# Attention in a fused two-layer kernel: turned blocks and their values dealt out one by one between the items of scores

## The chip, the cores and the metric

The kernel runs on one core of a Trainium2 chip. The metric is the device time of one execution in microseconds. The kernel before takes 2568.95 us, the median of 3 runs (2567.42 to 2571.15).

## What is computed

`reference` is a first block (an RWKV-7 group, a sparse attention group with three branches, a memory group, an output product) and a second block (retention, convolution, and a mixture of 64 experts). The change lies in the attention of the first block alone:

```python
def per_block(qb):                      # 128 queries at a time, 4 heads of 64
    ...
    s_c = jnp.einsum('bqhd,bcd->bhqc', qn, k_cmp) * scale      # compressed: 63 keys
    p_c = masked_softmax(s_c, cmp_end[None, :] <= tq[:, None])
    o_c = jnp.einsum('bhqc,bcd->bqhd', p_c, v_cmp)
    ...
    s_s = jnp.einsum('bqhd,bqkd->bhqk', qr, kg) * scale        # selected: here all keys up to the query
    p_s = masked_softmax(s_s, (kpos <= tq[None, :, None])[:, None])
    o_s = jnp.einsum('bhqk,bqkd->bqhd', p_s, vg)
    ...                                                         # window: the last 512 keys
    o_w = jnp.einsum('bhqk,bkd->bqhd', p_w, vwb)
...
o = g[..., 0:1] * o_c + g[..., 1:2] * o_s + g[..., 2:3] * o_w
o = head_rms_norm(o, out_g.reshape(Hn, D))
...
s = jnp.einsum('bthd,bmhd->bhtm', q, mem_k) * (MEM_HEAD_DIM ** -0.5)   # memory: 256 keys
o = jnp.einsum('bhtm,bmhd->bthd', jax.nn.softmax(s), mem_v)
```

With 1024 positions there are 16 selection blocks and 16 are chosen, so the selected branch is plain causal attention.

## The kernel before

**Units, items, steps.** The attention is 32 units, numbered u = 0 to 31. Four units in a row make a group: S (selected, causal keys), M (memory), W (window), C (compressed). A group is for one pair of query blocks of 128 (J = 0 to 3) and one pair of heads. S and W units have two items of scores, one for each query block, and M and C units have one item for both, so a group has six items: S.0, S.1, M, W.0, W.1, C. I call what TensorE does from one item of scores up to the next a slot, and name it by its unit: 20.1 is the slot that begins with the second item of unit 20. From unit 16 on the S and W items have more than 512 keys and take two PSUM banks for each of the two heads.

**What happens to an item.** TensorE writes scores (`pe_scores`, products recorded at L222). VectorE reduces each row to its maximum (L1604, and L1608 to join two banks), head 0 and then head 1. ScalarE takes the exponentials out of PSUM (L1626), head 0 and then head 1, and with that frees the banks for a later item. The rings of PSUM banks are three banks for scores up to unit 15 and four from unit 16, two for turned blocks (4 and 5) and two for outputs (6 and 7).

**What happens to a block of keys.** A unit has 1 to 8 blocks of keys; over all units these are the 100 entries of `STEPS`. Step k is: TensorE turns the block's probabilities (`pe_turn`, L1698: four transposes of 128x128 for two query blocks and two heads, or two where only one query block sees these keys); one engine copies the result to SBUF (`evac_turn`: ScalarE at L232 for even k, VectorE at L1771 for odd k); TensorE multiplies it by the values (`pe_values`, L222: four matmuls, or their half). Once per unit TensorE turns the scales of its output (`pe_scale_rows`, L1705, two transposes), ScalarE copies them (`act_scale_rows`, L232, 128x256), and when the unit's last values are done VectorE multiplies the output by them (`dve_values`, L1749) and for W and C adds it to the sum (L1756). Once per group there is the square of the output (ScalarE, L1784) and the small products of the mean square (`pe_mean_square`, 128x2).

**What sets the order.** Each engine's program is written out by one loop over v = 0 to 35, and an engine runs its instructions in that order, waiting at semaphores. In slot v TensorE writes the scores of unit v and turns the blocks of unit v-2, in pairs: two blocks are turned, then the values of the pair before are multiplied.

```python
        def products(ms):
            for m in ms:
                for k in PAIRS[m]:
                    pe_turn(pe, k)
                if m:
                    for k in PAIRS[m - 1]:
                        pe_values(pe, k)
```

`turn_parts(v)` gives the pairs of unit v-2: half of them (rounded up) go behind the first item of unit v and the rest behind the second, or all behind the only item. `pe_scale_rows` of the next unit follows a unit's last values. On VectorE `dve_values(v-3)` runs in slot v behind the second head's row maxima. The last parts of the RWKV group's last pair (`tail3`) are woven into the first slots on all engines. At the end a stage barrier (`end_attention`) closes the attention on every engine.

Of the kernel before, what the change touches and what calls it, by code (L numbers as in the profile page):

```python
# [159 lines left out]
def program(nc, inp, out):  # L160
# [1505 lines left out]
    def blocks_with(u, kb):  # L1666
# [6 lines left out]
    PAIRS = [[k for k, (v, kb) in enumerate(STEPS) if v == u][n:n + 2] for u in range(NU)  # L1673
             for n in range(0, len(keys_blocks(u)), 2)]
    PAIRS_OF = [[m for m, p in enumerate(PAIRS) if STEPS[p[0]][0] == u] for u in range(NU)]

# [44 lines left out]
    def pe_values(pe, k):  # L1721
# [17 lines left out]
        if last_of_unit(k) and u + 1 < NU:  # L1739
            pe_scale_rows(pe, u + 1)  # L1740
# [106 lines left out]
    def turn_parts(v):  # L1847
        its = list(range(len(items(v)))) if v < NU else []
        ms = PAIRS_OF[v - 2] if 2 <= v < NU + 2 else []
        half = (len(ms) + 1) // 2 if len(its) == 2 else len(ms)  # L1850
        return its, ms[:half], ms[half:]

    NV = NU + 4

    def pe_attention(pe):
# [9 lines left out]
        def products(ms):  # L1865
            for m in ms:
                for k in PAIRS[m]:
                    pe_turn(pe, k)
                if m:
                    for k in PAIRS[m - 1]:  # L1870
                        pe_values(pe, k)
                else:
                    pe_scale_rows(pe, 0)

        for v in range(NV):
            its, ms0, ms1 = turn_parts(v)
            if its:
                pe_scores(pe, v, 0)
            next(tail3, None)
            if group_at(v, 7) is not None:  # L1880
                pe_mean_square(pe, group_at(v, 7))
            products(ms0)
            if len(its) == 2:
                pe_scores(pe, v, 1)
            next(tail3, None)
            products(ms1)
            if v == NU + 2:
                for k in PAIRS[-1]:
                    pe_values(pe, k)
        pe_norm_rows(pe)  # L1890

    def evac_pairs(eng, which, ms):
        for m in ms:
            for k in PAIRS[m]:
                evac_turn(eng, which, k)

    def dve_attention(dve):
        tail3 = dve_tail(dve, NP - 1)
        for v in range(NV):
            its, ms0, ms1 = turn_parts(v)  # L1900
            if its:
                dve_scores(dve, v, 0, (0,))
            if group_at(v, 7) is not None:
                dve_gate(dve, group_at(v, 7))
                dve_mean_square(dve, group_at(v, 7))
            evac_pairs(dve, 1, ms0[:1])
            if its:
                dve_scores(dve, v, 0, (1,))
# [1665 lines left out]
```

## Time and profile before

| | |
|---|---|
| median of 3 runs | 2568.95 us (2567.42 to 2571.15) |
| the profiled execution, its own time | 2565.65 us |
| its span | 2563.8 us |
| busy: TensorE, its weight loads, VectorE, ScalarE, GpSimd | 2325.4, 1480.5, 809.7, 539.3, 563.3 us |
| mean granted TensorE clock | 0.957 of full |
| L222, all matmuls of that helper | 14681 in 1593.7 us |
| L1626, exponentials | 160 in 76.8 us |
| L1604, row maxima | 128 in 62.4 us |
| L1698, transposes of blocks | 360, first at 697.4 us, last at 905.0 us |

Busy time is the sum over an engine's instructions, and TensorE's ends are modelled, so differences between starts say more than durations do. The idle time of an engine is put down to what ended it. Between the span (first to last instruction) and the execution's own time lie 1.85 us. The attention lies from about 691 us to about 913 us of the span.

### The profile page before, as it was taken

To read this page: it belongs to the slowest core of one execution; us is meant where nothing else is said; L and a number is where in the kernel's file an instruction comes from. 1 tells how busy PE (TensorE), PEld (TensorE's weight loads), DVE (VectorE), ACT (ScalarE), POOL (GpSimd) and SP (SyncE) were. 2 spreads that over 40 slices of the span, in tenths; PEclk is the share of its full clock that TensorE was granted. 3 is DMA by queue.
4 is the path that set the end of the run, shared out by engine and by line. 5 is a ranking of instruction groups with operands and counts; after the bars stand their busy time and mean duration, and the time that the engine had idled before them with its cause. 6 is when DMAs were issued, how large, how long until landed. Compare 5 with 4: busy or idle time off the path is not lost.

```text
span 2563.8 us, 42089 instructions
## 1 busy us (share of the span) xinstructions
PE 2325.4 (91%) x18337; PEld 1480.5 (58%) x18337; DVE 809.7 (32%) x1748; ACT 539.3 (21%) x1127; POOL 563.3 (22%) x418
## 2 busy tenths in 40 slices
PE   8999987888788999999999997998889999888887
PEld 7888776667555554788888553433334444444342
DVE  4111315663556633322223343212122111111115
ACT  4111213342355522211111342000000000000002
POOL 5333433331110013423322011111111111111110
PEclk9999999998889999999999998999999999999999
DMA  5223110003110021211111528999999999999997
GB/s 196 88 91 131 74 75 28 12 28 116 60 67 1 1 91 66 82 42 58 58 48 66 219 79 329 429 430 429 429 420 427 429 430 428 430 428 429 430 429 296
DMA packets 73950, 538.40 MB, mean 210 GB/s; under 512 B 14153, under 2 KB 16457, under 8 KB 48033
## 3 DMA queue, kind: packets, MB, share of 16 engines
q1 hardware_dynamic: 58464, 507.54, 48.1%
q0 software_dynamic: 10240, 16.82, 1.7%
q10 hardware_dynamic: 5056, 11.28, 1.5%
q8 instruction: 147, 2.41, 0.4%
q14 instruction: 43, 0.34, 0.0%
HBM read 502.55 MB, written 43.52 MB: 213 GB/s over the span
## 4 chain that ended last, share of the span: by engine, by line
PE 71%; DMA 16%; DVE 6%; issue 3%; ACT 3%; POOL 0%; POOLq 0%; DVEq 0%; SPq 0%; ACTq 0%
PE banks L222 44%; DMA arena<-in_wg 15%; PE banks L227 8%; PE banks L229 8%; PE banks L228 8%; PE banks L1698 2%; ACT arena L1626 1%; ACT arena L232 1%; PE banks L2988 1%; DMA arena<-spill 1%; DVE arena L1604 1%; DVE arena L1131 0%; DVE arena L3292 0%; DVE arena L838 0%; PE banks L1705 0%
## 5 line engine op out<-in xcount | busy, mean ns | idle before, releaser
L222 PE MATMUL banks<-arena 64*64 64x64 f32 (+11 forms) x14681 | 1593.7, 352 | 171.2 <-DMA arena<-in_wg 51.1
L222 PEld LDWEIGHTS banks<-arena 64*64 64x64 f32 (+4 forms) x14681 | 874.4, 153 | 823.8 <-issue 718.9
L232 ACT ACTIVATE arena<-banks 128x512 f32<-128x512 f32 (+5 forms) x349 | 194.2, 566 | 945.1 <-PE banks L222 555.2
L2982 POOL DMA_INDIRECT yb<-arena x64 | 65.0, 1016 | 787.0 <-DVE arena L3102 766.2
L3102 DVE TENSOR_SCALAR arena<-banks,arena 128x512 f32<-128x512 f32 x64 | 48.0, 751 | 501.0 <-PE banks L222 501.0
L227 PE MATMUL banks<-h1h,w2s 128*128 128x512 f32 x448 | 177.9, 397 | 1.7 <-DVE h1l L2039 1.7
L228 PE MATMUL banks<-h1l,w2s 128*128 128x512 f32 x448 | 175.8, 392 | 0.0
L229 PE MATMUL banks<-h1h,w2s 128*128 128x512 f32 x448 | 175.6, 392 | 0.0
L227 PE MATMUL banks<-hh,wlo 128*128 128x512 f32 x432 | 172.5, 399 | 0.0
L229 PE MATMUL banks<-hh,wlo 128*128 128x512 f32 x432 | 171.1, 396 | 0.0
L228 PE MATMUL banks<-hl,wlo 128*128 128x512 f32 x432 | 169.8, 393 | 0.0
L3094 ACT ACTIVATE arena<-banks 128x256 f32<-128x256 f32 x64 | 24.6, 384 | 534.2 <-PE banks L222 534.2
L2185 POOL TENSOR_TENSOR w2s<-arena,w2s 128x1024 fp32r<-128x1024 f32 x28 | 70.3, 2512 | 186.7 <-DVE w2s L2176 186.7
L3127 DVE COPY arena<-banks 128x512 f32<-128x512 f32 x64 | 44.3, 692 | 188.3 <-PE banks L222 188.3
L227 PEld LDWEIGHTS banks<-h1h,w2s 128*128 128x128 f32 x448 | 85.3, 191 | 19.1 <-issue 1.9
L229 PEld LDWEIGHTS banks<-h1h,w2s 128*128 128x128 f32 x448 | 84.9, 190 | 18.1
L228 PEld LDWEIGHTS banks<-h1l,w2s 128*128 128x128 f32 x448 | 85.0, 190 | 17.1
L229 PEld LDWEIGHTS banks<-hh,wlo 128*128 128x128 f32 x432 | 81.3, 188 | 20.2
L227 PEld LDWEIGHTS banks<-hh,wlo 128*128 128x128 f32 x432 | 81.0, 188 | 20.2 <-issue 1.9
L228 PEld LDWEIGHTS banks<-hl,wlo 128*128 128x128 f32 x432 | 81.0, 187 | 20.2 <-issue 0.2
L1626 ACT ACTIVATE arena<-banks,arena 128x256 f32<-128x256 f32 (+4 forms) x160 | 76.8, 488 | 12.9 <-DVE arena L1604 10.8
L1604 DVE TENSOR_REDUCE arena<-banks 128x1 f32<-128x512 f32 (+5 forms) x128 | 62.4, 510 | 54.2 <-PE banks L222 53.8
(261 smaller groups left out, 1718.7 us busy)
## 6 DMA issues: line engine op xcount, KB each, us to landing
arena<-in_wg SPq DMA_DIRECT2D x64, 2048.0 KB, 31.5
arena<-in_wd SPq DMA_DIRECT2D x64, 2048.0 KB, 29.9
arena<-in_wu SPq DMA_DIRECT2D x63, 2048.0 KB, 25.3
arena<-in_w SPq DMA_DIRECT2D x55, 512.0 KB, 3.4
spill<-arena SPq DMA_DIRECT2D x27, 512.0 KB, 2.6
arena<-spill SPq DMA_DIRECT2D x27, 512.0 KB, 5.5
arena<-in_wo SPq DMA_DIRECT2D x16, 512.0 KB, 7.1
arena<-yb SPq DMA_DIRECT2D x8, 1024.0 KB, 12.9
```

Source lines behind the costliest of these rows:

```text
L222: return pe.e.matmul(o, l, r, start=start, stop=stop)
L227: pe.e.matmul(o, lh, rh, start=start, stop=False)
L228: pe.e.matmul(o, lh, rl, start=False, stop=False)
L229: return pe.e.matmul(o, ll, rh, start=False, stop=stop)
L232: return act.e.activation(o, i, ACT.Copy)
L1604: dve.e.tensor_reduce(o, i, AX.X, ALU.max, negate=True).then_inc(s("row_max").sem, 1)
L1626: t = act.e.activation(Pb[br][:, h, jj, 512 * x:512 * x + n], i, ACT.Exp, bias=mx[:, u % 4, 0, c:c + 1], accum_out=rs[:, u % 4, x, c:c + 1])
L1698: t = pe.e.transpose(b.t[0:n, c * 128:(c + 1) * 128], Pb[br][:, h, j_, at:at + n], ident)
L2185: pool.e.tensor_tensor(wl[:, 1, :, :], w2r[n % 2][:, :, :], wl[:, 0, :, :].bitcast(F32), ALU.subtract).then_inc(s("w2_low").sem, 1)
L2982: return pool.e.indirect_dma_start(yb, bass.IndirectOffsetOnAxis(ap=six[:, col:col + 1].bitcast(U32), axis=0), src[:, :], None, bounds_che ...
L3102: dve.e.tensor_scalar(ys[e % 2][:, :], u.t[:, :], gat[:, e:e + 1], None, ALU.mult).then_inc(u.free.sem, 1)
L3127: dve.e.tensor_copy(four(Gs[1][:, :]), rows_of_wd(u.t[:, :])).then_inc(u.free.sem, 1)
```

## The change

`PAIRS` and `turn_parts` are gone. `SLOTS` says which steps each slot takes: the S unit's steps go over the two W slots and the C slot of the same group, and the steps of M, W and C over the two S slots and the M slot of the next group. Values lie two steps behind: turn k, then values k-2. The scale rows of a unit are turned between a turned block and the values behind it. VectorE and ScalarE walk the same lists, and `dve_values` runs behind the step that holds the unit's last values.

```diff
+    SLOTS = {(v, it): range(0) for v in range(NU + 6) for it in range(1 if v % 2 else 2)}
+    for _u in range(0, NU, 4):
+        _n = FIRST[_u + 1] - FIRST[_u]
+        _a = -(-_n // 3)
+        _b = -(-(_n - _a) // 2)
+        SLOTS[_u + 2, 0], SLOTS[_u + 2, 1], SLOTS[_u + 3, 0] = cut(FIRST[_u], (_a, _b, _n - _a - _b))
+        _n = FIRST[_u + 4] - FIRST[_u + 1]
+        _a, _b = 4 if _n >= 7 else 2, min(2, _n // 3)
+        SLOTS[_u + 4, 0], SLOTS[_u + 4, 1], SLOTS[_u + 5, 0] = cut(FIRST[_u + 1], (_a, _n - _a - _b, _b))
+
+    ROWS_AT = {(FIRST[u] if u == 0 else min(FIRST[u] + 1, max(FIRST[u], FIRST[u - 1] + 3))): u for u in range(NU)}
+    DONE_AT = {FIRST[u + 1] + 1: u for u in range(NU)}
...
-        if last_of_unit(k) and u + 1 < NU:
-            pe_scale_rows(pe, u + 1)
...
-            products(ms0)
-            if len(its) == 2:
-                pe_scores(pe, v, 1)
-            next(tail3, None)
-            products(ms1)
+        for v in range(NV):
+            for it in range(1 if v % 2 else 2):
+                if v < NU:
+                    pe_scores(pe, v, it)
+                next(tail3, None)
+                if it == 0 and group_at(v, 7) is not None:
+                    pe_mean_square(pe, group_at(v, 7))
+                for k in SLOTS[v, it]:
                     pe_turn(pe, k)
+                    if k in ROWS_AT:
+                        pe_scale_rows(pe, ROWS_AT[k])
+                    if k >= 2:
+                        pe_values(pe, k - 2)
...
+    def dve_step(dve, k):
+        evac_turn(dve, 1, k)
+        if k in DONE_AT:
+            dve_values(dve, DONE_AT[k])
+
+    def act_step(act, k):
+        evac_turn(act, 0, k)
+        if k in ROWS_AT:
+            act_scale_rows(act, ROWS_AT[k])
...
+                if v < NU:
+                    dve_scores(dve, v, it, (0,))
...
+                for k in steps[:1]:
+                    dve_step(dve, k)
+                if v < NU:
+                    dve_scores(dve, v, it, (1,))
                 next(tail3, None)
+                if it == 0 and 1 <= v <= NU:
+                    dve_scale(dve, v - 1)
+                for k in steps[1:]:
+                    dve_step(dve, k)
...
+                for k in steps[:1]:
+                    evac_turn(act, 0, k)
+                if v < NU:
+                    act_scores(act, v, it, (0,))
+                for k in steps[:1]:
+                    if k in ROWS_AT:
+                        act_scale_rows(act, ROWS_AT[k])
+                for k in steps[1:3]:
+                    act_step(act, k)
+                if v < NU:
+                    act_scores(act, v, it, (1,))
                 next(tail3, None)
+                for k in steps[3:]:
+                    act_step(act, k)
```

From unit 16 on the steps of the slots S.0, S.1, M, W.0, W.1, C are, before and now:

| group | before | now |
|---|---|---|
| units 16 to 19 | 2, 2, 1, 4, 2, 2 | 4, 1, 2, 2, 2, 2 |
| units 20 to 23 | 4, 2, 1, 4, 2, 2 | 4, 3, 2, 2, 2, 2 |
| units 24 to 27 | 4, 2, 1, 4, 4, 2 | 4, 3, 2, 3, 3, 2 |
| units 28 to 31 | 4, 2, 1, 4, 4, 2 | 4, 3, 2, 3, 3, 2 |

Behind the last scores 7 steps are left before, and 9 now. No transpose, product, copy or wait is added or removed: the same instructions stand in another order on TensorE, VectorE and ScalarE, and those of GpSimd and SyncE stay where they were.

The first place is TensorE in slot 20.1, behind its scores; the last two rows of each piece are the scores of unit 21 (M). Before:

```order
L1698 MATMUL banks<-arena 128x128 [waits bank4_free]
L1698 MATMUL banks<-arena 128x128 x3
L1698 MATMUL banks<-arena 128x128 [waits bank5_free]
L1698 MATMUL banks<-arena 128x128
L222 MATMUL banks<-arena 64x256 x4
L222 MATMUL banks<-arena 128x256 [waits bank1_free,bank0_free]
L222 MATMUL banks<-arena 128x256 x3
```

Now:

```order
L1715 MATMUL banks<-arena 128x128 [waits bank4_free]
L1715 MATMUL banks<-arena 128x128 x3
L222 MATMUL banks<-arena 64x256 [waits TT_first]
L222 MATMUL banks<-arena 64x256
L1715 MATMUL banks<-arena 128x128 [waits bank5_free]
L1715 MATMUL banks<-arena 128x128 x3
L222 MATMUL banks<-arena 64x128 x2
L1715 MATMUL banks<-arena 128x128 [waits bank4_free]
L1715 MATMUL banks<-arena 128x128 x3
L222 MATMUL banks<-arena 64x256 x2
L222 MATMUL banks<-arena 128x256 [waits bank1_free,bank0_free]
L222 MATMUL banks<-arena 128x256 x3
```

Two steps in two runs of equal work have become three steps in six runs.

The second place is ScalarE in the same slot, between the scale rows (128x256 copy) and the exponentials of unit 21. The copies L232 are of turned blocks 46 and 48. Before:

```order
L232 ACTIVATE arena<-banks 128x512 [waits values,bank4_full] x2
L1626 ACTIVATE arena<-banks,arena 128x512 [waits row_max]
L1626 ACTIVATE arena<-banks,arena 128x256
L1626 ACTIVATE arena<-banks,arena 128x512 [waits row_max]
L1626 ACTIVATE arena<-banks,arena 128x256
```

Now:

```order
L232 ACTIVATE arena<-banks 128x512 [waits values,bank4_full]
L1626 ACTIVATE arena<-banks,arena 128x512 [waits row_max]
L1626 ACTIVATE arena<-banks,arena 128x256
L232 ACTIVATE arena<-banks 128x512 [waits values,bank4_full]
L1626 ACTIVATE arena<-banks,arena 128x512 [waits row_max]
L1626 ACTIVATE arena<-banks,arena 128x256
```

The copy of block 48 has moved from ahead of both heads' exponentials to between them.

The third place is VectorE in slot 22.0 (first item of a W unit), from head 0's row maxima to head 1's. Before:

```order
L1604 TENSOR_REDUCE arena<-banks 128x1 [waits bank2_full]
L1604 TENSOR_REDUCE arena<-banks 128x1 [waits bank0_full]
L1608 TENSOR_TENSOR arena<-arena 128x1 [waits row_max]
L1771 COPY arena<-banks 128x512 [waits values,bank5_full]
L1604 TENSOR_REDUCE arena<-banks 128x1 [waits bank3_full]
```

Now:

```order
L1604 TENSOR_REDUCE arena<-banks 128x1 [waits bank2_full]
L1604 TENSOR_REDUCE arena<-banks 128x1 [waits bank0_full]
L1608 TENSOR_TENSOR arena<-arena 128x1 [waits row_max]
L1786 COPY arena<-banks 128x512 [waits values,bank5_full]
L1764 TENSOR_TENSOR arena<-banks,arena 128x256 [waits bank6_full,TT_first]
L1771 TENSOR_TENSOR arena<-arena 128x256 [waits bank6_free]
L1604 TENSOR_REDUCE arena<-banks 128x1 [waits bank3_full]
```

The output of unit 18 is now scaled and summed between the two heads' row maxima; before it stood behind them.

## Rows read from the trace of the kernel before

**Rows 1.** Busy time by stretch: stretch, length, engines, TensorE's clock, DMA share, GB/s.

```profile
697.00:752.00 55.00, 46.91 (x397) 32.10 (x396) 28.26 (x86) 30.15 (x93) 7.51 (x10) 0.85 0.01 1
780.00:908.00 128.00, 113.23 (x923) 72.07 (x922) 82.25 (x214) 75.10 (x253) 11.04 (x18) 0.98 0.00 1
908.00:1474.00 566.00, 556.43 (x2481) 407.95 (x2482) 173.20 (x329) 108.50 (x196) 154.77 (x79) 0.98 0.24 83
```

**Rows 2.** Waits of TensorE from 697 to 908 us: total, times, longest.

```profile
PE banks L222 <- ACT arena L1626: 20.0, 23, 2.7
```

**Rows 3.** Waits of the DMA queue on SyncE.

```profile
SPq L1997 <- DVEq L237: 164.4, 1, 164.4
```

**Rows 4.** TensorE in order of time, slots 20.1 to 22.0: start, length, operation, [idle before].

```profile
815.80 0.87 PE L1698 MATMUL banks<-arena 128*128 128x128 f32 x6
816.61 1.08 PE L222 MATMUL banks<-arena 128*64 128x256 f32 x8
819.22 1.14 PE L222 MATMUL banks<-arena 64*128 64x256 f32 x8 [1.53 <-ACT arena L1626]
820.28 0.65 PE L1698 MATMUL banks<-arena 128*63 128x128 f32 x4
820.87 0.87 PE L222 MATMUL banks<-arena 128*64 128x256 f32 x8
821.67 0.44 PE L1705 MATMUL banks<-arena 128*128 128x128 f32 x2
...
823.78 0.60 PE L222 MATMUL banks<-arena 64*128 64x128 f32 x8 [0.51 <-ACT arena L1626]
824.32 1.09 PE L1698 MATMUL banks<-arena 128*128 128x128 f32 x8
```

**Rows 5.** VectorE in order of time, slot 20.1: head 0's maxima to head 1's.

```profile
815.36 1.02 DVE L1604 TENSOR_REDUCE arena<-banks 128x1 f32<-128x512 f32 x2 [1.16 <-PE banks L222]
816.42 0.16 DVE L1608 TENSOR_TENSOR arena<-arena 128x1 f32<-128x1 f32 x1
816.72 0.42 DVE L1771 COPY arena<-banks 128x256 f32<-128x256 f32 x1
817.06 1.01 DVE L1604 TENSOR_REDUCE arena<-banks 128x1 f32<-128x512 f32 x2
```

**Rows 6.** ScalarE in slot 20.1: head 1's first exponentials.

```profile
818.30 0.69 ACT L1626 ACTIVATE arena<-banks,arena 128x512 f32<-128x512 f32 x1
```

**Rows 7.** TensorE in order of time, runs of transposes and of values.

```profile
825.34 0.65 PE L222 MATMUL banks<-arena 63*64 63x256 f32 x4
825.92 0.44 PE L1705 MATMUL banks<-arena 128*128 128x128 f32 x2
...
902.87 0.87 PE L1698 MATMUL banks<-arena 128*128 128x128 f32 x6
903.68 1.08 PE L222 MATMUL banks<-arena 128*64 128x256 f32 x8
904.69 0.65 PE L1698 MATMUL banks<-arena 128*63 128x128 f32 x4
905.27 0.87 PE L222 MATMUL banks<-arena 128*64 128x256 f32 x8
```

**Rows 8.** VectorE in slot 22.0: a copy, then an output scaled and summed.

```profile
825.01 0.69 DVE L1771 COPY arena<-banks 128x512 f32<-128x512 f32 x1
...
826.61 0.42 DVE L1749 TENSOR_TENSOR arena<-banks,arena 128x256 f32<-128x256 f32 x1
827.07 0.42 DVE L1756 TENSOR_TENSOR arena<-arena 128x256 f32<-128x256 f32 x1
```

**Rows 9.** TensorE's longest wait in the attention, in order of time.

```profile
720.10 2.06 PE L222 MATMUL banks<-arena 64*128 64x256 f32 x16 [2.72 <-ACT arena L1626]
```

**Rows 10.** Busy time in stretches of 3 us around that wait.

```profile
717.00:720.00 3.00, 0.38 (x4) 0.14 (x2) 1.25 (x6) 2.97 (x6) 0.61 (x1) 1.00 0.00 0
720.00:723.00 3.00, 2.35 (x20) 1.72 (x22) 1.02 (x4) 1.58 (x8) 0.00 (x0) 0.50 0.00 0
```

More of the change, by code:

```diff
@@ L1671, in program, with cut @@
     STEPS = [(u, kb) for u in range(NU) for kb in keys_blocks(u)]
-    PAIRS = [[k for k, (v, kb) in enumerate(STEPS) if v == u][n:n + 2] for u in range(NU)
-             for n in range(0, len(keys_blocks(u)), 2)]
-    PAIRS_OF = [[m for m, p in enumerate(PAIRS) if STEPS[p[0]][0] == u] for u in range(NU)]
+    FIRST = [[k for k, (v, _) in enumerate(STEPS) if v == u][0] for u in range(NU)] + [len(STEPS)]
+    def cut(first, sizes):
+        at = [first + sum(sizes[:n]) for n in range(len(sizes) + 1)]
+        return [range(a, b) for a, b in zip(at, at[1:])]
+    SLOTS = {(v, it): range(0) for v in range(NU + 6) for it in range(1 if v % 2 else 2)}
[9 more added lines that the diff above has]
+    DONE_AT = {FIRST[u + 1] + 1: u for u in range(NU)}
+    assert len(ROWS_AT) == len(DONE_AT) == NU and sum(map(len, SLOTS.values())) == len(STEPS)
     def last_of_unit(k):
@@ L1843, in act_norm_rows @@
         act.e.activation(nm[:, :, :], nm[:, :, :], ACT.Sqrt).then_inc(s("o_root").sem, 1)
[L1847 to L1851, printed above, removed]
     NV = NU + 4
@@ L1899, in dve_attention @@
         for v in range(NV):
[L1900 to L1908, printed above, removed]
[L1909 to L1921 removed]
+            for it in range(1 if v % 2 else 2):
+                steps = SLOTS[v, it]
+                if v < NU:
+                    dve_scores(dve, v, it, (0,))
+                if it == 0 and group_at(v, 7) is not None:
+                    dve_gate(dve, group_at(v, 7))
+                    dve_mean_square(dve, group_at(v, 7))
+                for k in steps[:1]:
+                    dve_step(dve, k)
+                if v < NU:
+                    dve_scores(dve, v, it, (1,))
+                next(tail3, None)
+                if it == 0 and 1 <= v <= NU:
+                    dve_scale(dve, v - 1)
+                for k in steps[1:]:
+                    dve_step(dve, k)
+            if v % 2:
                 next(tail3, None)
[L1923 removed]
+            if v == NU + 2:
+                for u in (NU - 2, NU - 1):
+                    if FIRST[u + 1] + 1 >= len(STEPS):
+                        dve_values(dve, u)
             if v == 0:
```

55 lines of the change are left out of this document (6 added, 49 removed).

## The prediction

> **What bounds the kernel now.** I read the busy time by stretch first. Between 697 and 908 us TensorE is the busiest engine by far: in the longest quiet stretch, 780 to 908 us, it is busy for 113.2 of 128 us, VectorE for 82.3 and ScalarE for 75.1 [rows 1]. The waits come next. TensorE waited 20.0 us in all for ScalarE's exponentials, in 23 waits [rows 2]: it wants to write the next scores into banks that still hold the ones before. That is the whole sum that better cover could bring back, 0.8% of the run. Then I asked whether time in this stage reaches the end. SyncE's first load of the next stage stood 164.4 us behind the barrier at the end of the attention [rows 3], and the stage after it keeps TensorE busy 556 of 566 us [rows 1], so it gives nothing back. A microsecond here is a microsecond of the run.
>
> Last comes the order of time in one slot, 20.1 [rows 4 to 6]. Its scores end at 815.80. Head 0's maxima and their joining take until 816.58, VectorE copies a turned block from 816.72, head 1's maxima run from 817.06 to 818.07, head 1's first exponential from 818.30 to 818.99, and the next scores start at 819.22. So the slot lasts 3.42 us whatever TensorE does in it, and its two steps cover all but 1.53. A slot lasts as long as the longer of two things: TensorE's own steps (its work), and this way through VectorE and ScalarE (its chain).
>
> **TensorE's price of a step.** A run of eight transposes lasts 1.02 us to the next start (824.32 to 825.34), one of six 0.81, one of four 0.58 [rows 4, 7]. Each transpose is about 0.107, and a run costs 0.15 above that. Values of two full blocks last 1.01 (903.68 to 904.69), of one block 0.58 (825.34 to 825.92) [rows 7]: 0.43 a block and again 0.15 a run. The scale rows last 0.36 behind values (821.67 to the next scores is 2 x 0.107 + 0.15). So a change between transposes and values costs TensorE 0.15 us. In pairs a step costs 0.43 + 0.43 + 0.15 = 1.01 us, singly 1.16.
>
> Counted in the program's order, the attention has 178 such runs before and 250 now: from slot 16.0 to 31 they go from 103 to 152, behind the last scores from 10 to 19, and the other 14 lie in the first half. The scale rows now lie beside a turned block and no longer open a run, which is in this count. 72 runs x 0.15 = 10.8 us of new work for TensorE. What of it lies in slots that wait for their chain is free, what lies in slots bound by their work is paid. The price has bounds: scale rows and transposes that follow each other have the same shape and show no more than about 0.06 between them, so 0.06 x 72 = 4.3 us is one end; a gain from it I exclude, as no product goes away. The other end is 0.17 (0.81 - 0.64 in the run of six), 12.2 us. I take 0.15, which four rows agree on.
>
> The Trainium skill ("TensorE: Matmul & The Clock Gate", Step-by-step: what each phase is for) says that TensorE's queue pulls the next weight load ahead of the matmul that runs. By that rule a change of run would be free and the 10.8 us fall to nothing. The rows above show 0.15 us a run in this kernel, so I keep that, and the rule stands as the second rival.
>
> **The slots from 16.0 on.** Take units 20 to 23, whose slots hold 4, 2, 1, 4, 2, 2 steps before and 4, 3, 2, 2, 2, 2 now.
> - 20.0: bound by work. 3.84 us before by the prices above (0.79 + 1.01 + 0.27 + 0.98 + 0.79 for its five runs), and four more runs make it about 4.6: +0.7.
> - 20.1: three steps are 3.3 us of work. The chain grows: ScalarE's copy of block 48 now stands between the two heads' exponentials, and block 48 is turned 2.1 us behind the scores (1.16 + 0.94). A copy starts 0.69 behind the start of its transposes (824.32 to 825.01) [rows 4, 8], so it runs from 2.8 to 3.3, and the exponential with its sum ends at 4.0, against 3.42: +0.6. The third step does not shorten the slot, since the copy of it has become its chain.
> - 21: 3.50 before (820.28 to 823.78, bound by the wait of 0.51) [rows 4]. Two steps fill the wait; VectorE's copy between its maxima adds a little: +0.2.
> - 22.0: 4.0 before, by work. Two steps fewer are 2.3 us of work, but the chain is now 4.05: head 0's maxima end 0.7 behind the scores, a copy takes it to 1.3, then unit 18's output is scaled and summed for 0.85 (two operations of 0.42) [rows 8], head 1's maxima end at 3.3 and the exponential at 4.0. Nothing is gained: 0.
> - 22.1 and 23: two steps each, before and now, and hardly another chain; the scale rows have left 23: -0.1.
>
> That is +1.3 us (0.7 + 0.6 + 0.2 - 0.1, rounded). The same count for units 16 to 19 gives +1.0 (16.0 takes two more steps and its wait fills, 16.1 has one step in a chain of 3.5 and waits over 2, 18.0 changes from work to chain). Units 24 to 27 give +0.3 (24.1 has its copy early, 26.1 loses a step that bound it). Units 28 to 31 give +1.3. Sum +4.0.
>
> **Behind the last scores.** Nine steps where there were seven, none with a chain to hide in: two steps of 0.86 and ten changes of 0.15, +3.2 us. The two steps came from the front: slots 2 to 11 hold 18 steps where they held 20, -1.7.
>
> **The slots up to 15.** Units 12 to 15 hold eleven steps either way: 4, 1, 2, 2, 1, 1 for 2, 2, 1, 2, 2, 2. The four-step slot costs 1.5 us more, the others end by their chain of about 2 us (one bank: maxima, then one exponential) and give back most: +0.7. In 6.1 and 10.1 the finished output of the C unit now waits, on VectorE, for TensorE's values ahead of a head's maxima. Queued behind it are those maxima, the exponentials, ScalarE's square, and TensorE's mean-square products, which now find one step or none ahead of them. In 10.1 that is about 3.8 us for the square to be ready (maxima, a head's exponentials, the other's, the square at 0.6 or so each, and the steps between) against 2.0 of TensorE's work; of the 1.8 I count +1.4, as such waits are there already in part; in 6.1 I take +1.1. I choose these with least ground: between nothing and 2 us each.
>
> **Sum.** 4.0 + 3.2 - 1.7 + 0.7 + 1.4 + 1.1 = +8.7 us. The profiled execution took 2565.65, so it would take 2574.4. The median of the runs is 3.3 above it, and on that the forecast is 2577.6; I put 2577. With every copy and output on time and the chains at 3.0 us the slots from 16.0 on come out 4 us faster and not 4 slower; with 0.17 for a run and chains 0.3 longer in ten slots the sum is about +13.
>
> **Rivals.**
> 1. *The cover works: faster.* The waits of 1.5 to 2 us sit behind the second items, where three steps now stand for two in three groups of four. If the copy between the exponentials doesn't hold up the second head (its block turned sooner than I reckon, or ScalarE late anyhow), 20.1, 24.1 and 28.1 end by work at 3.3 and not by chain. For it speaks that ScalarE is idle for 53 of 128 us [rows 1]; against it, that W.0 had four steps and no wait to speak of, and now has two or three. It decides if W.0's chain is under 3.0. Time: -4.5 from 16.0 on, and -1.5 in the rest, 2563.
> 2. *Runs cost nothing where they are new.* Then the 5.5 us of the sum that are changes of run in work-bound slots (4 x 0.6 in S.0, 1.5 in the end, some 1.6 elsewhere) go, and +3 is left: 2572, no measurable change. For it speaks that fresh waits could take some of them in.
> 3. *TensorE's clock.* At 717 to 720 us TensorE was busy 0.38 of 3 us, behind a wait of 2.72, and the granted clock was 0.50 in the stretch after, 1.2 of 2.4 GHz [rows 9, 10]. That wait comes from ScalarE's table loads and stays. A slot such as 6.1 or 16.1, whose wait grows to 2 us and more, can call up another such stretch, in which each microsecond of work takes two: for a stretch of 10 us +5, and 2582. The Trainium skill ("TensorE: Matmul & The Clock Gate", HAM oscillation) has the same: work behind an idle gap starts cold. But the stretch with the wait of 1.53 at 819.22 has a clock of 0.98 all the same [rows 1, 4].
>
> **How the numbers follow.** My forecast has 0.45, the first rival 0.21, the second 0.24, the third 0.10. Within 0.2% (5.1 us, about what a measurement of this kernel can tell from none) is 2563.8 to 2574.1. Slower by more takes the forecast (0.45, less a little of its low end) and the third: 0.52. Same takes most of the second and the edges of its neighbours: 0.27. Faster takes the first: 0.21. The range goes from 2561 to 2589: from just past the first rival to the forecast with the high prices and a stretch of half clock in it. The forecast's own range is 2573 to 2584.
>
> **What would show it.** The span from the first transpose to the last (697.4 to 905.0) should grow by about 8 us. The start-to-start of a step's transposes and values should be 0.58 and 0.58. TensorE's waits for exponentials should stay near 20 us, but sit at 16.1, 18.0 and 22.0; slot 20.1 should last 4.0 and 22.0 4.05. If the waits fall below 12 us, the first rival holds. If the single runs last under 0.50 each, the second does. A clock of 0.50 in stretches where it was 1.00 is the third.

## The result, and the profile after it

The kernel after takes 2586.39 us (median of 4 runs, 2582.54 to 2589.36), the kernel before 2569.55 beside it (4 runs). The ratio is 1.0066, with a 95% interval of 1.0054 to 1.0078. It is slower by 16.8 us; the forecast was about 8. The profiled execution of after took 2587.5 us, so it stands for the median.

Busy time by stretch comes first. The columns are those of [rows 1]. The stretches are cut at the same slots in both kernels: first transposes to slot 10, slots 10 to 15, the slots from 16.0 to the scores of unit 31, and what lies behind those. Before:

```profile
697.00:741.00 44.00, 36.84 (x316) 25.93 (x316) 20.94 (x70) 24.45 (x77) 4.29 (x7) 0.85 0.00 1
741.00:780.00 39.00, 35.66 (x294) 22.69 (x290) 25.92 (x57) 22.79 (x71) 6.04 (x7) 0.94 0.29 109
780.00:895.00 115.00, 101.07 (x815) 63.84 (x816) 75.18 (x196) 69.88 (x235) 9.81 (x16) 0.98 0.00 1
895.00:905.00 10.00, 10.00 (x95) 7.25 (x92) 5.34 (x14) 4.83 (x18) 1.23 (x2) 1.00 0.01 2
```

After:

```profile
699.00:745.00 46.00, 38.78 (x278) 23.94 (x276) 19.20 (x66) 20.93 (x69) 4.29 (x7) 0.68 0.01 1
745.00:790.00 45.00, 39.01 (x310) 23.55 (x310) 26.95 (x60) 25.90 (x75) 6.21 (x8) 0.96 0.24 94
790.00:916.00 126.00, 114.15 (x822) 64.53 (x820) 75.69 (x195) 71.17 (x238) 9.65 (x16) 0.93 0.00 1
916.00:930.00 14.00, 13.55 (x110) 8.22 (x110) 6.20 (x16) 5.47 (x20) 1.23 (x2) 1.00 0.01 1
```

VectorE's and ScalarE's work hardly changed, TensorE's busy time and length grew, and the clock fell in two places: from 0.85 to 0.68 in the first stretch and from 0.98 to 0.93 in the third. From the first transposes to the last the stage lasts 230.1 us where it lasted 207.7, which is 22.4 more. That is more than the 16.8 of the runs, and at least a part of that is chance: the profiled run of before was 3.3 us under the median of its runs. Behind the stage nothing changed: from its end to the end of the span it is 1658.7 us before and 1656.1 after.

The waits of TensorE in the stage, total, times and longest, against [rows 2], and the next stage's first load against [rows 3]:

```profile
PE banks L222 <- ACT arena L1626: 17.7, 18, 2.9
PE banks L1722 <- DVE arena L1764: 0.8, 3, 0.3
SPq L2002 <- DVEq L237: 181.1, 1, 181.1
```

So TensorE did not wait more for the exponentials than before (20.0). The load stood 181.1 us behind the barrier, so the stage still ends later by each microsecond that is lost in it.

The steps themselves, in TensorE's order of time (start, length, operation, idle before). First slots 20.0 to 22.0, which answer to [rows 4]:

```profile
825.40 0.66 PE L1715 MATMUL banks<-arena 128*128 128x128 f32 x4
...
831.69 0.65 PE L1715 MATMUL banks<-arena 128*128 128x128 f32 x4
832.27 0.65 PE L222 MATMUL banks<-arena 128*64 128x256 f32 x4
832.85 0.66 PE L1715 MATMUL banks<-arena 128*128 128x128 f32 x4
...
835.91 1.14 PE L222 MATMUL banks<-arena 64*128 64x256 f32 x8 [0.86 <-ACT arena L1626]
836.98 0.44 PE L1715 MATMUL banks<-arena 128*128 128x128 f32 x2
...
841.21 0.65 PE L1715 MATMUL banks<-arena 128*128 128x128 f32 x4
...
845.40 1.63 PE L222 MATMUL banks<-arena 64*128 64x512 f32 x16 [1.35 <-ACT arena L1626]
```

A step's transposes and its values last 0.58 and 0.58 from start to start (831.69, 832.27, 832.85). Slot 20.0 lasts from 825.40 to the end of its work at 830.08, 4.68 us (forecast 4.6); 20.1 lasts 4.22 with a wait of 0.86 (forecast 4.0); 22.0 lasts 4.19 with a wait of 1.35 (forecast 4.05). ScalarE in 20.1 shows why the third step shortened nothing:

```profile
832.87 0.68 ACT L1626 ACTIVATE arena<-banks,arena 128x512 f32<-128x512 f32 x1
834.50 0.60 ACT L232 ACTIVATE arena<-banks 128x512 f32<-128x512 f32 x1 [0.40 <-PE banks L1715]
835.00 0.68 ACT L1626 ACTIVATE arena<-banks,arena 128x512 f32<-128x512 f32 x1
```

The copy of block 48 (L232) waited for its transposes and started 2.81 us behind the scores, between the two heads' exponentials. VectorE in 22.0, against [rows 8]:

```profile
841.60 0.16 DVE L1608 TENSOR_TENSOR arena<-arena 128x1 f32<-128x1 f32 x1
841.90 0.69 DVE L1786 COPY arena<-banks 128x512 f32<-128x512 f32 x1
842.51 0.41 DVE L1764 TENSOR_TENSOR arena<-banks,arena 128x256 f32<-128x256 f32 x1
843.02 0.43 DVE L1771 TENSOR_TENSOR arena<-arena 128x256 f32<-128x256 f32 x1
843.37 0.88 DVE L1604 TENSOR_REDUCE arena<-banks 128x1 f32<-128x512 f32 x2
```

Between head 0's joined maximum (841.60) and head 1's maxima (843.37) lie a copy and an output: 1.77 us, in which no score moves on.

Last the clock, in stretches of 3 us as in [rows 10]. After:

```profile
702.00:705.00 3.00, 3.00 (x28) 2.07 (x28) 1.09 (x3) 0.66 (x4) 0.00 (x0) 0.50 0.02 5
708.00:711.00 3.00, 3.00 (x22) 1.66 (x18) 0.93 (x5) 0.89 (x3) 0.00 (x0) 0.50 0.00 0
723.00:726.00 3.00, 1.24 (x14) 0.99 (x16) 0.78 (x5) 2.23 (x6) 0.61 (x1) 0.88 0.00 0
726.00:729.00 3.00, 3.00 (x26) 1.79 (x22) 0.56 (x2) 1.11 (x4) 0.00 (x0) 0.50 0.00 0
```

and the stretch of before that answers to the first of these:

```profile
702.00:705.00 3.00, 3.00 (x40) 2.18 (x35) 1.40 (x6) 1.19 (x5) 0.00 (x0) 1.00 0.00 0
```

In these 3 us TensorE was busy throughout in both, with 28 matmuls at 0.50 after and 40 at 1.00 before. They are not the same piece of work, as the stage of after began 2.0 us later. Between the first two rows of after, and ahead of them, TensorE also waited, at the same half clock:

```profile
696.00:699.00 3.00, 1.89 (x22) 1.46 (x22) 1.63 (x8) 1.94 (x8) 0.61 (x1) 0.50 0.00 0
705.00:708.00 3.00, 2.45 (x32) 2.03 (x32) 1.63 (x10) 1.85 (x10) 0.61 (x1) 0.50 0.01 3
```

Followed this way from the first transposes to the last, TensorE stood at half clock (1.2 of 2.4 GHz) for 22.6 us before and for 49.8 after. The first stretch lasts 20.5 us from 691, where it lasted 10.2 from 689 (both begin ahead of the first transposes), the second 17 us from 725 where it lasted 10 from 720, and four of 3 to 7 us follow where there were three of 3.

**Where the 22.4 us went.** A us at half clock does about half a us of work (in before the eight transposes at 726.16 took 1.88 us to the next start, where such a run takes 1.02 at full clock), so each is counted as 0.5 of loss. That is an upper bound where TensorE waited in it, as it did for parts of the first stretch.

| part of the stage | longer by | of it half clock | rest, at full clock | forecast |
|---|---|---|---|---|
| first scores to 16.0 (88.6, now 97.3) | 8.7 | 7.8 (15.5 us more) | 0.9 | 1.5 |
| 16.0 to the scores of 31 (115.3, now 125.8) | 10.5 | 5.8 (11.6 us more) | 4.7 | 4.0 |
| behind them | 3.2 | 0 | 3.2 | 3.2 |
| sum | 22.4 | 13.6 | 8.8 | 8.7 |

The sum of work and chains came out as forecast. As much again and half is the clock's, which the forecast had left to a rival. This split is of one execution of after; how far it is the program's is for the experiments.

### The profile page after: what moved, and what is told of

Read it like the earlier page. It is cut to its first block, busy times and chain, and to the rows that moved or that the text cites. A ratio compares the mean times of both kernels' runs of the same rounds, so it can differ in the third digit from the quotient of the medians.

```text
span 2585.6 us, 42089 instructions
## 1 busy us (share of the span) xinstructions
PE 2350.0 (91%) x18337; PEld 1485.3 (57%) x18337; DVE 809.6 (31%) x1748; ACT 540.9 (21%) x1127; POOL 563.2 (22%) x418
## 4 chain that ended last, share of the span: by engine, by line
PE 72%; DMA 16%; DVE 6%; issue 3%; ACT 3%; POOL 0%; POOLq 0%; DVEq 0%; SPq 0%; ACTq 0%
PE banks L222 45%; DMA arena<-in_wg 15%; PE banks L227 8%; PE banks L229 8%; PE banks L228 8%; PE banks L1715 2%; ACT arena L232 1%; PE banks L2993 1%; ACT arena L1626 1%; DMA arena<-spill 0%; DVE arena L1604 0%; DVE arena L1131 0%; DVE arena L3297 0%; DVE arena L3287 0%; DVE arena L1151 0%
## 5 line engine op out<-in xcount | busy, mean ns | idle before, releaser
L222 PE MATMUL banks<-arena 64*64 64x64 f32 (+11 forms) x14681 | 1616.8, 354 | 171.2 <-DMA arena<-in_wg 52.5
L232 ACT ACTIVATE arena<-banks 128x512 f32<-128x512 f32 (+5 forms) x349 | 193.1, 566 | 930.1 <-PE banks L222 553.2
```

The source lines that it names most:

```text
L222: return pe.e.matmul(o, l, r, start=start, stop=stop)
L232: return act.e.activation(o, i, ACT.Copy)
```

## The experiments

The experiments ask this: does the time go by the number of runs (changes between transposes and values), by the grown chains on VectorE and ScalarE, or by the clock; and if the clock, does it hang on the front of the attention or on waits. In the table "stage" is from the first transposes to the last in the profile. "At full clock" is the stage less half of its half-clock time. "Waits" are those for exponentials and all of TensorE's. "Runs" are counted in one way for all kernels, in the program's order; by it before has 172 and after 241 where the forecast counted 178 and 250, so the difference is 69 and not 72. Before was run again beside each group of kernels, with medians from 2569.16 to 2572.56 us, so kernels are compared by their ratios, or by how far they lie over the before beside them (after: 16.8 us). The profiles are one for each kernel but before; the stage of one profile and the median of the runs need not agree.

| kernel | runs of TensorE | stage | half clock | at full clock | waits | ratio to before, 95% |
|---|---|---|---|---|---|---|
| before | 172 | 207.7 | 22.6 | 196.4 | 20.0 / 24.3 | 1 |
| after | 241 | 230.1 | 49.8 | 205.2 | 17.7 / 25.0 | 1.0066 [1.0054, 1.0078] |
| before, singly | 248 | 240.2 | 49.9 | 215.3 | 23.8 / 32.6 | 1.0113 [1.0093, 1.0134] |
| after, in pairs | 204 | 228.7 | 53.2 | 202.1 | 17.1 / 28.1 | 1.0072 [1.0051, 1.0093] |
| after, old slots | 238 | 221.0 | 36.4 | 202.8 | 14.3 / 21.3 | 1.0019 [1.0001, 1.0037] |
| old slots, pairs | 182 | 222.5 | 39.6 | 202.7 | 18.4 / 29.8 | 1.0042 [1.0024, 1.0061] |
| after, nothing between heads | 241 | 224.1 | 43.2 | 202.5 | 10.7 / 22.3 | 1.0042 [1.0029, 1.0056] |
| after, old front | - | 220.0 | 29.5 | 205.3 | 15.5 / 22.2 | 1.0052 [1.0035, 1.0069] |
| before, singly in front | 192 | 213.5 | 26.0 | 200.5 | 21.6 / 26.2 | 1.0036 [1.0024, 1.0049] |
| before, filled | 172 | 207.4 | 19.1 | 197.9 | 13.3 / 17.7 | 0.9984 [0.9974, 0.9994] |
| before, filled in front too | 172 | 204.0 | 12.1 | 198.0 | 11.1 / 15.2 | 0.998 [0.9968, 0.9992] |
| after, filled | 241 | 228.1 | 43.1 | 206.6 | 11.8 / 19.0 | 1.0052 [1.0034, 1.007] |
| after, filled in front too | 241 | 225.5 | 36.3 | 207.4 | 9.0 / 16.6 | 1.006 [1.0043, 1.0077] |

**Before once more.** A second profile of before shows what a repeat of the same program does to the clock of the stage.

> The kernel before, for a second profile. All theories: 2565 to 2576. Theory B wants the half clock in the attention of this second profile well under the 51 us of the changed kernel; if it is near 45 here too, the 23.6 us of the first profile were luck and the clock is no part of the change.

It took 2568.54 us. The stage as one stretch, in the first profile and then in this one:

```profile
697.40:905.10 207.70, 183.26 (x1508) 119.51 (x1506) 127.20 (x334) 121.95 (x399) 21.38 (x32) 0.95 0.06 22
```

```profile
699.80:907.50 207.70, 183.26 (x1508) 119.50 (x1506) 127.18 (x334) 121.95 (x399) 21.34 (x32) 0.95 0.06 22
```

The length is the same, TensorE's busy time too, and the half-clock time is 22.6 us in both. So here the clock repeated with the program; the last experiment shows a case in which it did so less well. What differs between the two executions (2.3 us of span) lies outside the stage.

**Before, singly.** TensorE alone takes values singly behind single transposes; the slots, the distance and all other engines stay as before.

```
             for m in ms:
+                late = list(PAIRS[m - 1]) if m else []
                 for k in PAIRS[m]:
                     pe_turn(pe, k)
-                if m:
-                    for k in PAIRS[m - 1]:
-                        pe_values(pe, k)
...
+                    if late:
+                        pe_values(pe, late.pop(0))
+                for k in late:
+                    pe_values(pe, k)
...
```

> The kernel before, with one thing of the change: TensorE multiplies the values of a block right behind each turned block, inside the same slots and pairs. VectorE and ScalarE keep the order of before. TensorE has 248 runs of equal work in the attention where it had 172. Theory A (a change between transposes and values costs 0.15 us, and that is the change's main cost): 76 x 0.15 = 11.4 us of work, some 4 of it hidden in slots that wait anyway, so 2577, with half clock near the 29 us of before. Theory B (work in single blocks keeps TensorE less active and lets its clock fall for longer, which is where the other half of the 17 us comes from): over 2582, with 50 us or more of half clock in the attention. Theory C (the steps per slot and the order of the other engines are the cause, singles cost nothing): 2570.

2600.92 us, 28.4 over the before beside it, where after itself is 16.8 over. Its stage:

```profile
698.60:938.80 240.20, 206.96 (x1508) 122.22 (x1506) 127.30 (x334) 122.47 (x399) 21.37 (x32) 0.90 0.05 19
```

It is longer than before's by 32.5 us. The parts add up to about that: 13.6 by the clock, 11.4 by 76 runs of 0.15, and some 8 by waits, of which TensorE now has 32.6 us in all where it had 24.3. The work of TensorE is the same products in another order. So dealing them out singly is enough to bring down both speed and clock. After loses less with nearly as many runs; whether the longer distance or the other engines' orders do that was not run apart.

**Before, singly in the front.** The same up to slot 15 only (`... if m and v < 16 else []`), 20 runs more.

> The kernel before, with values singly behind turned blocks (as e1) only in the slots up to 15; from 16 on in pairs as before. 192 runs against 172: 3 us of work. e1 lost 28 us with 76 runs. If the loss goes by the run (A, with its share of the clock), this is a quarter of it: 2577 to 2579. If the front, where the half clock of the changed kernel is longest (37 of 51 us before 745 us), is where singles hurt through the clock (B), more than half is here: 2583 to 2588, with half clock in the attention of 35 us or more against 24. If the front is harmless: 2573.

2577.0 us, 1.0036. The stage grows by 5.8 us: 3.0 for 20 runs, 1.7 by the clock (26.0 against 22.6), the rest waits. The front is not special: 20 of 76 runs bring about a fifth of the loss in the profiled stage (5.8 of 32.5) and a little over a quarter in the runs (7.8 of 28.4). Single values alone don't bring the stretches of 20 and 17 us of half clock that after has in this part.

**After, in pairs.** TensorE takes the change's own slots two steps at a time.

```
-                for k in SLOTS[v, it]:
-                    pe_turn(pe, k)
-                    if k in ROWS_AT:
-                        pe_scale_rows(pe, ROWS_AT[k])
-                    if k >= 2:
-                        pe_values(pe, k - 2)
+                steps = list(SLOTS[v, it])
+                for n in range(0, len(steps), 2):
+                    for k in steps[n:n + 2]:
+                        pe_turn(pe, k)
+                    for k in steps[n:n + 2]:
+                        if k in ROWS_AT:
+                            pe_scale_rows(pe, ROWS_AT[k])
+                        if k >= 2:
+                            pe_values(pe, k - 2)
```

> The changed kernel, but in each slot TensorE turns two blocks and then multiplies the values of two (where the slot has two left). Steps per slot, VectorE and ScalarE are as changed. 204 runs where the changed kernel has 241. Theory A: 37 x 0.15 = 5.6 us less work, 2581 to 2583. Theory B: the clock recovers as well, the attention's half clock goes from 57 us back towards 30, 2570 to 2574. Theory C: 2586, as the changed kernel.

2589.88 us, 17.3 over the before beside it: no faster. 37 runs fewer are 5.6 us of work, but at full clock the stage is only 3.1 shorter, and the clock took about half of that back (53.2). Its waits in the stage:

```profile
PE banks L222 <- ACT arena L1626: 17.1, 17, 2.9
PE banks L1722 <- DVE arena L1764: 4.1, 6, 0.7
```

The second row was 0.8 in after: VectorE is ordered for single steps, so it empties a bank of outputs (L1764) later than values in pairs want it.

**After, old slots.** The change with the steps laid to the slots as before: unit v-2 in slot v, the pairs' larger half in item 0.

```
+    SLOTS = {key: range(0) for key in SLOTS}
+    for _u in range(NU):
+        _n = FIRST[_u + 1] - FIRST[_u]
+        _v = _u + 2
+        _h = _n if _v % 2 or _v >= NU else min(_n, 2 * (((_n + 1) // 2 + 1) // 2))
+        SLOTS[_v, 0] = range(FIRST[_u], FIRST[_u] + _h)
+        if not _v % 2:
+            SLOTS[_v, 1] = range(FIRST[_u] + _h, FIRST[_u] + _n)
```

> The changed kernel, singly, with the steps per slot of before (unit v-2 in slot v). TensorE has 238 runs. Theory A: only the part of the loss that comes from singles stays, 2577 to 2580. Theory B (singles): the half clock stays near 57 us and the time near 2583 to 2586. Theory C (steps per slot): 2570 to 2573, half clock near 30 us.

2576.71 us (10 runs), 4.2 over the before beside it, so the table of slots costs some twelve of the 16.8 us. Its runs spread more than others, from 2566.2 to 2584.4. The stage:

```profile
694.00:915.00 221.00, 199.57 (x1508) 117.33 (x1507) 126.68 (x333) 122.81 (x399) 21.35 (x32) 0.92 0.06 20
```

At full clock it is 2.4 shorter than after's, and it has 13.4 us less half clock, which is 6.7. The longest wait for exponentials fell from 2.9 to 1.8 us. The stage is still 13.3 us longer than before's in the profiles, three times what the runs show, so profiles of single executions do not give the size of such a difference.

**Old slots and pairs.** Both edits together.

> The changed kernel's order on VectorE and ScalarE (outputs scaled right behind the step that ends a unit, copies between the exponentials), with the steps per slot of before and TensorE in pairs: 182 runs where e3 has 238 and before 172. Theory A: 56 x 0.15 = 8.4 us less work than e3 (2576.7), part of it lost to outputs that come late: 2569 to 2572, so the same as before. If it lands at 2576 again, pairs give nothing back when the other engines follow the single order, as e2 against the changed kernel.

2582.34 us, 11.0 over the before beside it, where the old slots with single steps are 4.2 over; their intervals overlap. It is no faster for its 56 runs less, which are 8.4 us of work. Its waits:

```profile
PE banks L222 <- ACT arena L1626: 18.4, 22, 2.1
PE banks L1731 <- DVE arena L1773: 4.8, 7, 0.7
```

Again it is the late outputs, and 4 us more for exponentials: TensorE's waits grew from 21.3 to 29.8 us in all, and at full clock the stages are 202.7 and 202.8. So in two kernels a pair on TensorE saved nothing while VectorE and ScalarE kept the order for single steps.

**After, nothing between the heads' scores.** VectorE scales outputs behind head 1's maxima, ScalarE copies behind head 1's exponentials.

```
                 for k in steps[:1]:
-                    dve_step(dve, k)
+                    evac_turn(dve, 1, k)
                 if v < NU:
                     dve_scores(dve, v, it, (1,))
+                for k in steps[:1]:
+                    if k in DONE_AT:
+                        dve_values(dve, DONE_AT[k])
...
-                for k in steps[1:3]:
-                    act_step(act, k)
                 if v < NU:
...
-                for k in steps[3:]:
+                for k in steps[1:]:
                     act_step(act, k)
```

> The changed kernel, with VectorE's scaling of a finished output behind the maxima of both heads, and ScalarE's copies of the second and later blocks behind the exponentials of both heads. The prediction put 0.6 us on slot 20.1 and its like for the copy in the middle, and the chain of 4.05 in W.0 on the scaling in the middle. If that is so, the chains fall to about 3.3 in five to eight slots: 4 to 6 us faster than the changed kernel, 2581. If ScalarE and VectorE are late for another reason: 2586. Theory B has the clock as the larger part, so at most 3 us come back unless the half clock goes too.

2582.67 us, 10.1 over the before beside it where after is 16.8 over; the two intervals just touch. The waits:

```profile
PE banks L222 <- ACT arena L1626: 10.7, 10, 2.9
PE banks L1722 <- DVE arena L1764: 4.6, 5, 1.3
```

The waits for exponentials fell by 7.0 us, and those in 20.1 and 22.0 are gone, as forecast. More than half of it (3.8) came back as a wait for outputs, now that they are scaled later. All of TensorE's waits together fell by 2.7 us, which is what the stage lost at full clock (205.2 to 202.5); 6.6 us less half clock give the other 3.3.

**Filling the waits.** Four kernels test the clock by itself: TensorE gets products that nobody reads where it would have waited. They are idle products of 128x256 (two matmuls each in the records), into a bank that is free.

```
+    def pe_fill(pe, k, n):
+        w = ps["turn", *STEPS[k]]
+        pe.wait_ge(w.free, w.v)
+        for _ in range(n):
+            mm(pe, w.t[:, 0:256], ident, con[:, 0:256], True, True)
```

Before, with two of them in each of seven slots with long waits, 14 in all:

> The kernel before with two idle products more (128x256) at the end of the slots 16.0, 16.1, 20.1, 24.1, 28.1, 18.1 and 22.1, where TensorE waited 1.4 to 2.05 us: 7 x 1.0 us, all inside the waits. Theory B: half clock falls by 5 us or more and the time by 2 to 4 us. Rival: same time as before, since the waits cover the work and the clock is set by something else.

2567.64 us, ratio 0.9984: with 14 products more it is faster than before, by little, with an interval that ends under 1. Half-clock time is 19.1 us for 22.6, waits for exponentials are 13.3 for 20.0. From 780 us on, where the products are, the 4.9 us of half clock are all gone. But in the profile the stage is only 0.3 us shorter, so where the 3.7 us of the runs lie is not shown.

The same and five more in slot 6.0, ahead of the wait of [rows 9]:

> e6 (before with two idle products in each of seven long waits from 780 us on), and five more idle products of 128x256 in slot 6.0 of the front, where TensorE waits 2.72 us at 717 to 720 us ahead of 10 us of half clock. Theory B: the stretch of half clock from 721 to 731 us goes or shrinks by half, and with it 2 to 5 us of time: 2563 to 2565. Rival: the half clock there comes from the slot's light work and not from the wait, and stays; then 2567 to 2568, as e6.

2563.82 us, 0.998, the fastest of all. Its stage, and then the 3-us stretches of [rows 10]:

```profile
696.80:900.80 204.00, 188.54 (x1545) 123.43 (x1544) 127.32 (x334) 121.84 (x399) 21.34 (x32) 0.97 0.06 22
...
717.00:720.00 3.00, 3.00 (x18) 2.19 (x16) 1.98 (x7) 2.97 (x4) 0.61 (x1) 1.00 0.00 0
720.00:723.00 3.00, 1.65 (x22) 1.11 (x22) 1.01 (x4) 2.19 (x10) 0.00 (x0) 1.00 0.00 0
```

and TensorE there:

```profile
717.95 2.32 PE L222 MATMUL banks<-arena 128*128 128x256 f32 x10
720.83 1.19 PE L222 MATMUL banks<-arena 64*128 64x256 f32 x16 [0.55 <-ACT arena L1626]
```

The wait of 2.72 us is 0.55, the clock stays 1.00 where it was 0.50, and the same 16 matmuls last 1.19 us instead of 2.06. The stage is shorter by 3.7 us though TensorE is busy 5.3 longer. So half clock behind that wait cost time, and cover for the wait removed it.

After, with eleven of them from slot 16.0 on (one in each even slot of two or three steps), and then with five more in 6.0:

> The changed kernel with one idle product more (128x256, its result overwritten by the next transposes) at the end of each slot of an S or W unit from unit 16 on that holds two or three steps: 11 products of 0.43 us and 0.15 for the run. They fill part of the waits for exponentials. Theory B (the clock falls because TensorE waits in these slots): half clock from 790 us on goes from 17 us towards 5 and the time falls or stays although work is added: 2580 to 2585. Rival (the half clock has nothing to do with these waits): half clock stays near 260 us in the whole run, and the time is 2586 to 2590, up by what the fill doesn't hide.

> e5 (the changed kernel with eleven idle products from 790 us on) and five more idle products in slot 6.0, where the changed kernel waits 2.89 us at 722 to 725 us ahead of 17 us of half clock. Theory B: that stretch shrinks by 5 us or more and the time comes down by 3 to 8 us against e5 (2585.8): 2578 to 2583. Rival: no change, 2586.

2585.76 us and 2584.61 us, 14.4 and 15.5 over the before beside them where after is 16.8 over: their intervals and that of after overlap, so no gain is shown. The profiled stages are 2.0 and 4.6 us shorter, with 43.1 and 36.3 us of half clock for 49.8. The 13.5 us less in the last are worth 6.8, half of the clock's 13.6, but at full clock the stage is 2.2 longer; a third is left in the profile, and what reaches the median is smaller still. The first long stretch stayed: in the last kernel the clock is 0.50 from 693 to 708 us and 0.55 from there to 711.

**After, old front.** The old slots up to 15, the change's own from 16.0 on. Slot 16.0 takes only those of its steps that the old slots have not done.

> The changed kernel (singly, its order on VectorE and ScalarE) with the steps per slot of before in the slots up to 15 and its own from 16 on. e3, with the old steps everywhere, took 2576.7 against the changed kernel's 2586.4. If the ten microseconds between them sit in the front, where the changed kernel leaves slots with no step or one and has 37 of its 51 us of half clock: 2577 to 2580. If they sit in the slots from 16 on (chains of W.0 and S.1, waits of up to 2.2 us): 2583 to 2586. Half each: 2581.

2583.36 us (4 runs, 2581.3 to 2587.2), 3.0 less than after. The stage:

```profile
701.00:921.00 220.00, 197.30 (x1508) 115.93 (x1507) 127.37 (x333) 122.86 (x399) 21.33 (x32) 0.93 0.05 20
```

At full clock the stage is after's (205.3 and 205.2), and all of the 10.1 us that it is shorter is clock (29.5 us for 49.8). But the whole run gained 3 us and not 10, and against the old slots throughout, whose stage is 1.0 longer, the profile's span is 7.0 longer (2580.9, 2573.9). The same transposes ahead of the attention show where the 7 lie. Old front:

```profile
653.29 0.33 PE L986 MATMUL banks<-arena 128*128 128x128 f32 x1
```

Old slots:

```profile
646.39 0.33 PE L986 MATMUL banks<-arena 128*128 128x128 f32 x1
```

They are 6.9 us apart already there, in code that is the same in both. So those 7 us do not come from a stretch that the edit changes. In all 14 profiles, with the same code ahead of the attention, its first transposes begin between 694.0 and 701.5 us; in the two of before, at 697.4 and 699.8. Whether a program keeps its own value is open, and the runs of these two kernels differ too (13.8 and 4.2 us over the before beside them). The clock of the front is not set by its order alone either: up to slot 15 these two kernels have the same order, and yet TensorE stood at half clock up to 706 and from 721 to 734 with the old slots, and only from 693 to 703 and from 724 to 734 with the old front. One profile can therefore mislead by several us of clock; by the runs (13.8 over the before beside it, for 16.8) the old slots in the front bring 3 us, with an interval that overlaps after's.

## Why the prediction was right and wrong

**Right: the direction and the sum of work and chains.** At full clock the stage grew by 8.8 us where 8.7 were reckoned. The price of a run held. The same eight blocks near the end took 7.70 us before (896.99 to 904.69) and take 8.92 now (920.24 to 929.16), 1.2 more for eight runs more, 0.15 each. Before, the first of these rows:

```profile
896.99 1.07 PE L1698 MATMUL banks<-arena 128*128 128x128 f32 x8
```

After, the first and the one behind the last:

```profile
920.24 0.66 PE L1715 MATMUL banks<-arena 128*128 128x128 f32 x4
929.16 0.65 PE L1715 MATMUL banks<-arena 128*63 128x128 f32 x4
```

The end came out at +3.2 as reckoned. In the slots named, 20.0 took 4.68 us (4.6 forecast), 20.1 4.22 (4.0) and 22.0 4.19 (4.05). The waits for exponentials stayed near 20 us (17.7) and sit where they were forecast: 16.1 (2.23 for 1.58), 18.0 and 22.0 (1.35 each, where there was next to none), while that of 20.1 fell from 1.53 to 0.86.

**Right: the first two rivals fell.** The waits did not drop below 12, and block 48's copy did hold up the second head. And new runs cost as much as old ones: before with values singly lost 11.4 us to them, and more besides.

**Too high: 6.1 and 10.1.** The waits behind the squares were 0.28 in 6.1 and 0.29 in 10.1, where 1.1 and 1.4 us more were reckoned; over the stage such waits grew only from 1.2 to 1.4 us. The front's +1.5 was +0.9 all the same, so its other slots cost 1.7 more than reckoned, and the slots from 16.0 had +4.7 for +4.0. That the sum came within 0.1 us is in part luck.

**Wrong: the clock was left out of the sum.** The third rival named the mechanism, gave it 0.10 and one stretch of 10 us (+5). It was a term beside the forecast's and not an alternative to it: 27 us more at half clock, +13.6 us in the stage, more than all the rest. Two assumptions failed. One was that a stretch of half clock needs a wait that grew: the longest went only from 2.72 to 2.89 us, yet the stretch behind it went from 10 to 17 us. The other was that the same products in another order leave the clock alone where no long wait is: from 691 it stayed at half for 20.5 us, though behind the scores at 693.39 TensorE waited only 1.1, 0.7 and 0.6 us and was busy for 3.00 of 3 in two of the rows above. The Trainium skill ("TensorE: Matmul & The Clock Gate", A second HAM failure mode: psum-queue depth-cycling) tells of a kernel that idles briefly and often between groups of matmuls as it goes round its PSUM banks, and falls back to half clock by it. The runs agree in direction: filling waits in before took the half clock from 22.6 to 12.1 us.

In the profiled execution the forecast was 2574.4 and 2587.5 came. The 13.1 us between are 13.6 of clock and 0.1 of work and chains, 2.0 for a stage that began later (699.4 for 697.4), less 2.6 behind it (1656.1 for 1658.7). The median came out 9.4 above the forecast of 2577: the profiled run of after was 1.1 above its median, and that of before, on which the sum rests, 3.3 below.

**What stays open.** How much of the 13.6 us is in every run of after. Before, singly has as much half clock (49.9) and after in pairs more (53.2), and after's runs all lie 13 us and more above before's median, so it is no chance of one run; but the front's part of it moved by 10 us in kernels whose front is the same. And which property of the order holds the clock at half for 20 us: filled waits took 13.5 us of half clock out of after's stage and left the stretch up to 711 as it was. That first stretch takes two lengths only. It is 10.2 us in all six profiles with before's order on VectorE and ScalarE, singly or in pairs on TensorE, and with the change's order there it is 20.5 us in six profiles and 10.2 in two (old slots with pairs, old front), one of which has the same front as the old slots with its 20.4. So the order has a part in it and does not settle it.

## What to carry to other kernels

Where a clock of 0.50 shows anywhere in a stage, put a clock term into the sum for each edit that reorders TensorE there, and look at it stretch by stretch, not at the mean. Before you fill a wait with a step that others must copy or scale, follow that step through their engines: if its copy lands between a pair of dependent operations, the wait moves and does not shrink; a product that nobody reads has no such chain. Orders on several engines belong together, and taking back TensorE's part alone gained nothing here.

## What the runs showed of the hardware

- Idle products sped the kernel before up: 14 of them in seven waits gave 0.9984 [0.9974, 0.9994], 19 gave 0.998 [0.9968, 0.9992]. In the kernel after, 11 and 16 gave no gain that its intervals show.
- TensorE can stand at half clock while the trace shows it busy without a gap for 3 us (702 to 705 and 708 to 711 us in after), with short waits in between.
- The half-clock time of a stage can repeat (22.6 us in two executions of before) and yet differ by several us where the same front ran in two kernels.
- A change between transposes and values of 64 columns costs TensorE about 0.15 us at full clock: runs of 4, 6 and 8 transposes last 0.58, 0.81 and 1.02 us to the next start, and eight runs more near the end took 1.22 us more.
